# Leaving a loop of data-dependent length: fewer idle turns, a last tile in halves, and its sums tile by tile

## The chip, the cores and the metric

The kernel runs on one core of a Trainium2 chip. The metric is the device time of one execution in microseconds (us), the median of several runs. In what follows PE is the matrix engine (TensorE), DVE the vector engine, ACT the scalar engine, POOL is GpSimd, and SP the engine that only issues transfers. Each engine runs its own program; they wait for each other through semaphores.

## The reference, cut to what matters

The reference is one inference step of a small encoder layer, for 1024 prompt tokens and 64 sample tokens. The part of it that the change touches is the mixture of experts and the end of the layer:

```python
def trunk_layer(x, c, lp, pool_hist, k_hist, v_hist):
    ...
    h = (rmsnorm(x, norm_gains[2]) * (1 + sc_f) + sh_f).reshape(B * T, D)
    ffn = routed_moe(h, w_router, router_bias, w_gate, w_up, w_down) + swiglu(h, ws_gate, ws_up, ws_down)
    x = x + gt_f * rmsnorm(ffn.reshape(B, T, D), norm_gains[3])
```

Each of the 1088 tokens goes to 6 of 64 experts. An expert is `(silu(h @ wg) * (h @ wu)) @ wd` with widths 1024, 256 and 1024. The six results are weighted and added to the result of a shared expert; the sum of each token is then scaled by the inverse root of its mean square, by a gain, and added to `x`.

## The kernel before, in words

The tokens of each expert are cut into tiles of at most 128 (`P`). How many tiles there are depends on the routing, which the program computes itself: every expert has at least one, so tiles 0 to 62 are sure; the loop covers possible tiles from 63 up to 118. The number of the last one is read into a register `last` on each engine. Here it is 82.

`tiles` (line 597) writes the loop for PE, ACT, DVE and POOL alike. The sure tiles run in pairs (odd, even), because buffers alternate. The possible ones run in seven groups of eight: a group that begins behind `last` is skipped by one test, and in a group that begins before it each tile has a test of its own (`eng.If(i <= last)`). Nothing leaves the loop early: all seven groups are turned. `last_tile` (line 611) writes a step twice, for an even and an odd last tile, because its buffers differ.

The work on a tile is a pipeline over several passes. In the pass for tile i:

- PE (`tile`, behind line 2072): `act_t(i - 1)` transposes the activation of the tile before, `expert_in(i)` multiplies by gate and up weights, `x_t(i + 1)` transposes the tokens of the next tile (eight transposes, line 2027), `expert_out(i - 1)` makes the second projection of the tile before. That is four matmuls of 512 columns into PSUM bank 2 (the left half, line 2047, full precision) and six into bank 3 (the right half, in three rounded passes, lines 1779 to 1781). Behind the loop follow `act_t(last)` and `expert_out(last)`.
- ACT: SiLU, copies, `y_of(i - 1)` (line 1220), which scales both banks by the tokens' weights into a buffer `yw`, then `at_copy(i)` (lines 1202 and 1203), which copies the transposed activation into `aT` and its rounded part `aTh`. Behind the loop `y_of(last)`.
- DVE: products, rounding rests (`aTl`, line 1682), the columns of indices (`slot_columns`, lines 1641 and 1642) that scaling and scatter need. Behind the loop `slot_columns(last)`.
- POOL: `gather` (line 897) of tokens, and `scatter_add` (lines 901 to 908), which adds `yw` to the sums `y_acc` in DRAM by an indirect transfer, left half and right half each with its own semaphore `added[h]`. A half of a tile is issued when the same half of the tile before has landed.

Behind the last scatter the sums come back. When `added[0]` is complete SP loads the left halves of all nine row tiles (line 794); when `added[1]` is complete ACT loads the nine right halves (line 1249). Then ACT squares tiles in four groups (`LAST_GROUPS`, line 1255) and takes roots (line 1261), DVE scales (line 1712) and adds the old rows (line 1716), and SP and POOL store.

Of the kernel before, what the change touches and what calls it, by code (L numbers as in the profile page):

```python
# [31 lines left out]
ACT = mybir.ActivationFunctionType  # L32
AX = mybir.AxisListType

P = 128
D = 1024
# [3 lines left out]
NT = -(-N // P)  # L40
ROWS = [min(P, N - P * t) for t in range(NT)]
# [12 lines left out]
KF = DE // P  # L54
# [1 line left out]
EPS = 1e-6  # L56

MAX_TILES = -(-(N * TOPK + NE * P) // P)
GROUPS, GROUP = 7, 8
AHEAD = 3  # L60
assert NE - 1 + GROUPS * GROUP >= MAX_TILES and GROUP % 2 == 0 and NE % 2 == 0
TAB = P
CAP = NT * P
assert MAX_TILES + AHEAD + 1 <= TAB
# [20 lines left out]
def build(nc, x_prompt, x_sample, c_prompt, c_sample, state_pool, cache_k, cache_v, w_ada, b_ada,  # L85
# [3 lines left out]
    with ExitStack() as ctx:  # L89
# [3 lines left out]
        def sem(name):  # L93
            return ctx.enter_context(nc.semaphore(name))
# [126 lines left out]
        def y_t(t):  # L221
            return at((3 * WSLOT + D * t) % BIG, D)
# [80 lines left out]
        def bank(b):  # L303
            return ps[:, b, :]
# [21 lines left out]
        hlo_s = sem("hlo_s")  # L326
        mrow_s = sem("mrow_s")
        mcol_mm = sem("mcol_mm")
        x_in = [sem(f"x_in{t}") for t in range(NT)]
        w_out_s = sem("w_out_s")  # L330
        stg_t = sem("stg_t")
# [258 lines left out]


        BY_DMA = (0, 2, 4)

        def loads_of(t):
            return 4 if t in BY_DMA else 5

        def tiles(eng, tile, last):


            with eng.Fori(0, NE // 2 - 1) as p:  # L600
                tile(p * 2 + 1, 1)
                tile(p * 2 + 2, 0)
            with eng.Fori(0, GROUPS) as g:
                with eng.If(g * GROUP + (NE - 1) <= last):
                    with eng.Fori(0, GROUP // 2) as p:
                        for odd in (1, 0):
                            i = g * GROUP + p * 2 + (NE - odd)
                            with eng.If(i <= last):
                                tile(i, odd)

        def last_tile(eng, last, step):

            for odd in range(2):
                with eng.If((last & 1) == odd):
                    step(last, odd)
# [5 lines left out]
        def _(sp):  # L621
# [168 lines left out]
                    sp.dma_start(x1_t(t)[0:ROWS[t], :], x1_rows[P * t:P * t + ROWS[t], :]).then_inc(x_in[t], 16)  # L790
            last = sp.value_load(lasti[0:1, NE - 1:NE], min_val=NE - 1, max_val=MAX_TILES - 1)
            sp.wait_ge(added[0], 16 * (last + 3))
            for t in range(NT):
                sp.dma_start(y_t(t)[0:ROWS[t], HALF[0]], y_acc[0][P * t:P * t + ROWS[t], :]).then_inc(x_in[t], 16)
            summed = [t for t in range(NT) if t not in BY_DMA]
            for n, t in enumerate(summed):
                sp.wait_ge(fin_s, n + 1)
# [7 lines left out]
        def _(pool):  # L805
# [92 lines left out]
                                        in_offset=bass.IndirectOffsetOnAxis(ap=idxg[b][:, 0:1], axis=0),  # L898
                                        bounds_check=row_bound, oob_is_err=False).then_inc(gathered[b], 16)

            def scatter_add(i, b):
                pool.wait_ge(yw_s, i + 2)
                for h in range(2):
                    pool.wait_ge(added[h], 16 * (i + 2))
                    pool.sem_inc(pool_turn, 1)
                    pool.indirect_dma_start(out=y_acc[h], out_offset=bass.IndirectOffsetOnAxis(ap=idxs[b][:, 0:1], axis=0),  # L906
                                            in_=yw[b][:, HALF[h]], in_offset=None, bounds_check=row_bound, oob_is_err=False,
                                            compute_op=ALU.add).then_inc(added[h], 16)
# [25 lines left out]
                gather(i + AHEAD, 1 - odd)  # L934
                scatter_add(i - 1, 1 - odd)
            tiles(pool, tile, last)
            last_tile(pool, last, scatter_add)

            for b in range(3):
                pool.wait_ge(x1_st[b], 16 * (NT // 3))  # L940
# [6 lines left out]
        def _(act):  # L947
# [294 lines left out]
                at_copy(i)  # L1242
                round_next_down(i)
            tiles(act, tile, last)
            last_tile(act, last, y_of)

            act.wait_ge(added[1], 16 * (last + 3))
            for t in range(NT):
                act.dma_start(y_t(t)[0:ROWS[t], HALF[1]], y_acc[1][P * t:P * t + ROWS[t], :]).then_inc(x_in[t], 16)

            for g, (t0, t1) in enumerate(LAST_GROUPS):
# [468 lines left out]
        def _(pe):  # L1720
# [300 lines left out]
            def expert(i):  # L2021
                return pe.value_load(etab[0:1, bass.ds(i, 1)], min_val=0, max_val=NE - 1)
# [12 lines left out]
            def act_t(i):  # L2035
                pe.wait_ge(act_s, i + 1)
                for k in range(KF):
                    ins = pe.transpose(bank(5)[:, P * k:P * (k + 1)], act_m[:, P * k:P * (k + 1)], ident[:, :])
                ins.then_inc(at_mm, 1)

            def expert_out(i, e):
                pe.wait_ge(yw_s, i + 1)
                pe.wait_ge(dn_ready, e + 1)
                pe.wait_ge(aeh_s, i + 1)
                down = raw_of(e, 2).rearrange("p (k n) -> p k n", k=KF)
                for k in range(KF):
                    pe.matmul(bank(2), aT[:, k, :], down[:, k, 0:D - DN3], start=(k == 0), stop=(k == KF - 1))  # L2047
                pe.wait_ge(lo_dn, e + 1)
                pe.wait_ge(ael_s, i + 1)
                for k in range(KF):  # L2050
                    ins = passes(bank(3), aTh[:, k, :], aTl[:, k, :], right(hi_of(e, 2))[:, k, :], right(lo_of(e, 2))[:, k, :],
                                 k == 0, k == KF - 1)
                ins.then_inc(dn_mm, 1)
# [10 lines left out]
            def tile(i, odd):  # L2064
                e_out, e_in = expert(i - 1), expert(i)
                act_t(i - 1)
                expert_in(i, e_in)
                x_t(i + 1, 1 - odd)
                expert_out(i - 1, e_out)
            tiles(pe, tile, last)  # L2070
            act_t(last)
            expert_out(last, expert(last))


# [29 lines left out]
```

## Time and profile before

| | |
|---|---|
| median of 3 runs | 1409.87 us (1409.01 to 1411.11) |
| profiled execution | 1406.14 us, span 1404.4 us |
| PE busy | 1290.4 us (92%) |
| DVE, ACT, POOL busy | 840.4, 758.9, 528.6 us |
| scatters (two halves per tile) | 166, so 83 tiles, 0 to 82 |
| granted TensorE clock, mean | 0.968 of full speed |

The span is the time from the first to the last instruction of the profiled execution; its own time lies 1.74 us above. An engine is busy while it executes; branches, register steps and the issue of transfers are not counted. In the rows below an engine's name with a q behind it (DVEq, PEldq, SPq) stands for its sequencer, which reads the program and hands instructions on: its branches and register steps are listed there. PEld is PE's loading of weights. "issue" is time in which the engine waited for nothing that the profile shows. A granted clock of 1.00 is 2.4 GHz, 0.50 is 1.2 GHz.

### The profile page before, as it was taken

The numbers are of one execution on the slowest core, as the hardware profiler recorded it, in microseconds if no ns is written. First come the engines' busy times: TensorE is split into PE (matmuls) and PEld (weight loads), VectorE is DVE, ScalarE is ACT, GpSimd is POOL, SyncE is SP. The second block draws the span as 40 slices with busy tenths as digits, with TensorE's granted clock in tenths as the row PEclk, the third lists the DMA queues.
The fourth block names the chain that finished last, engine by engine and source line by source line (L and its number), as shares of the span: only waits on it lengthen the run. The fifth ranks groups of instructions, "written<-read, shape, count | busy, mean of one in ns | idle before, by whom it ended". The sixth has DMA issues, their size and how long they took to land.

```text
span 1404.4 us, 26841 instructions
## 1 busy us (share of the span) xinstructions
PE 1290.4 (92%) x6022; PEld 932.8 (66%) x6023; DVE 840.4 (60%) x1406; ACT 758.9 (54%) x1107; POOL 528.6 (38%) x366
## 2 busy tenths in 40 slices
PE   4999989999989899999999999999999999999960
PEld 2778965445447677767777777767776777777740
DVE  3711638348886646666666766666656566676625
ACT  4511147344345256666666766656666566676623
POOL 1100000024666313544454454445454545444440
PEclk9899989999999999999999999999999999999985
DMA  9875051312214348999999999999999999899848
GB/s 362 275 220 182 18 173 73 136 75 90 91 68 135 137 137 290 305 319 307 298 322 296 305 304 323 302 305 308 299 300 327 292 286 305 292 297 318 279 114 255
DMA packets 117875, 334.25 MB, mean 238 GB/s; under 512 B 26125, under 2 KB 31345, under 8 KB 114508
## 3 DMA queue, kind: packets, MB, share of 16 engines
q1 hardware_dynamic: 77232, 274.63, 54.6%
q0 software_dynamic: 39088, 56.73, 18.4%
q10 hardware_dynamic: 1516, 2.39, 0.5%
q8 instruction: 21, 0.34, 0.1%
q14 instruction: 18, 0.15, 0.0%
HBM read 305.65 MB, written 62.35 MB: 262 GB/s over the span
## 4 chain that ended last, share of the span: by engine, by line
PE 40%; DMA 34%; DVE 8%; SPq 8%; issue 5%; ACT 3%; POOL 1%; DVEq 0%; ACTq 0%; POOLq 0%
DMA raw<-in_w_up_dram 29%; PE ps L1779 9%; PE ps L1781 8%; PE ps L1780 8%; SPq L694 4%; PE ps L2047 3%; PE ps L1896 3%; DMA arena<-in_w_ada_dram 3%; PE ps L2027 2%; DMA y_acc<-arena 2%; SPq L765 2%; SPq L763 1%; PE ps L1774 1%; POOL arena L876 1%; PE ps L1832 1%
## 5 line engine op out<-in xcount | busy, mean ns | idle before, releaser
L906 POOL DMA_INDIRECT y_acc<-arena,idxs x166 | 313.1, 1886 | 366.2 <-DMA y_acc<-arena,idxs 221.4
L569 DVE TENSOR_TENSOR lo_ring<-raw,hi_gate_up (+1 forms) x128 | 287.6, 2288 | 141.9 <-ACT hi_gate_up L1143 137.8
L1143 ACT ACTIVATE hi_gate_up<-raw (+1 forms) x128 | 238.1, 1909 | 91.1 <-SPq L779 63.9
L1779 PE MATMUL ps<-hi_gate_up,xTh 128*128 x664 | 266.3, 401 | 6.8 <-DVE xTl L1637 4.2
L1780 PE MATMUL ps<-lo_ring,xTh 128*128 x664 | 259.3, 390 | 0.0
L1781 PE MATMUL ps<-hi_gate_up,xTl 128*128 x664 | 259.2, 390 | 0.0
L2047 PE MATMUL ps<-raw,aT 128*128 x332 | 158.9, 601 | 4.3 <-ACT aTh L1203 3.8
L1779 PEld LDWEIGHTS ps<-hi_gate_up,xTh 128*128 128x128 f32 x664 | 124.7, 188 | 36.6 <-issue 13.1
L1781 PEld LDWEIGHTS ps<-hi_gate_up,xTl 128*128 128x128 f32 x664 | 124.7, 188 | 24.9
L1780 PEld LDWEIGHTS ps<-lo_ring,xTh 128*128 128x128 f32 x664 | 124.8, 188 | 24.8
L1896 PE MATMUL ps<-wo,hT 128*128 128x512 f32 (+1 forms) x288 | 129.7, 606 | 1.0 <-ACT hT L1070 1.0
L1637 DVE TENSOR_TENSOR xTl<-ps,xTh 128x1024 fp32r<-128x1024 f32 x84 | 102.6, 1222 | 46.1 <-ACT xTh L1162 45.7
L897 POOL DMA_INDIRECT arena<-h_rows,idxg x86 | 93.5, 1088 | 94.0 <-DVE idxg L1646 64.4
L1220 ACT ACTIVATE arena<-ps,wcol 128x1024 f32<-128x1024 f32 x83 | 91.3, 1100 | 58.6 <-DVE idxs L1642 45.7
L876 POOL TENSOR_TENSOR arena<-arena 128x1024 f32<-128x1024 f32 (+1 forms) x9 | 22.0, 2440 | 260.4 <-DVE arena L1506 260.4
L1162 ACT ACTIVATE xTh<-ps 128x1024 fp32r<-128x1024 f32 x84 | 86.2, 1026 | 32.0 <-PE ps L2027 32.0
L1669 DVE TENSOR_TENSOR lo_ring<-raw,hi_down (+1 forms) x64 | 78.5, 1226 | 38.6 <-ACT hi_down L1207 24.3
L1896 PEld LDWEIGHTS ps<-wo,hT 128*128 128x128 f32 (+1 forms) x288 | 53.0, 188 | 66.4 <-issue 65.2
L1779 PE MATMUL ps<-hi_down,aTh 128*128 x166 | 96.1, 579 | 0.0
L1238 ACT ACTIVATE arena<-ps 128x256 f32<-128x256 f32 x82 | 31.6, 386 | 114.6 <-PE ps L1781 114.6
L2047 PEld LDWEIGHTS ps<-raw,aT 128*128 128x128 f32 x332 | 57.1, 192 | 46.5 <-issue 46.3
L2027 PE MATMUL ps<-ident,arena 128*128 128x128 f32 x672 | 87.0, 272 | 1.0 <-DMA arena<-h_rows,idxg 1.0
(308 smaller groups left out, 2072.0 us busy)
## 6 DMA issues: line engine op xcount, KB each, us to landing
raw<-in_w_gate_dram SPq DMA_DIRECT2D x128, 512.0 KB, 5.8
raw<-in_w_up_dram SPq DMA_DIRECT2D x128, 512.0 KB, 8.5
raw<-in_w_down_dram SPq DMA_DIRECT2D x64, 1024.0 KB, 12.5
arena<-in_w_ada_dram SPq DMA_DIRECT2D x24, 1024.0 KB, 7.9
arena<-in_x_prompt_dram SPq DMA_DIRECT2D x16, 512.0 KB, 4.1
arena<-mod_rows SPq DMA_DIRECT2D x8, 512.0 KB, 19.5
out_dram<-arena SPq DMA_DIRECT2D x8, 512.0 KB, 3.2
h_rows<-arena SPq DMA_DIRECT2D x8, 512.0 KB, 2.6
```

The lines of the kernel that those rows point to most:

```text
L569: return eng.tensor_tensor(lo_of(e, m), raw_of(e, m), hi_of(e, m).bitcast(F32), ALU.subtract)
L897: pool.indirect_dma_start(out=xg[b], out_offset=None, in_=h2_rows, in_offset=bass.IndirectOffsetOnAxis(ap=idxg[b][:, 0:1], axis=0), bounds ...
L906: pool.indirect_dma_start(out=y_acc[h], out_offset=bass.IndirectOffsetOnAxis(ap=idxs[b][:, 0:1], axis=0), in_=yw[b][:, HALF[h]], in_offset ...
L1143: act.activation(hi_of(e, m), raw_of(e, m), ACT.Copy).then_inc(round_gu, 1)
L1220: act.activation(yw[b], pair(2), ACT.Copy, scale=wcol[b][:, 0:1]).then_inc(yw_s, 1)
L1637: dve.tensor_tensor(xTl, pair(6).rearrange("p (k n) -> p k n", k=KD), xTh.bitcast(F32), ALU.subtract)\
L1779: pe.matmul(out, at_h, w_h, start=first, stop=False)
L1780: pe.matmul(out, at_h, w_l, start=False, stop=False)
L1781: return pe.matmul(out, at_l, w_h, start=False, stop=last)
L1896: ins = pe.matmul(bank(2 * (t % 2) + half)[0:ROWS[t], :], hT[:, k, P * t:P * t + ROWS[t]], wo[:, k, 512 * half:512 * half + 512], start=(k ...
L2027: ins = pe.transpose(pair(6)[:, P * k:P * (k + 1)], xg[b][:, P * k:P * (k + 1)], ident[:, :])
L2047: pe.matmul(bank(2), aT[:, k, :], down[:, k, 0:D - DN3], start=(k == 0), stop=(k == KF - 1))
```

## The change

It has four parts. The possible tiles run in pairs through a near part of 24 tiles, with one test per pair and a second one inside it, and through a far part of 32 tiles, which one test skips as a whole. ACT scales the last tile by halves, the left one when a new semaphore count says that bank 2 is done, and POOL scatters each half when it is scaled. The sums of row tiles 0 to 2 are loaded as before; those of tiles 3 to 8 are loaded by SP alone, both halves of a tile one behind the other, when the right scatter has landed too, and ACT takes a root of no use ahead of its own loads. And PE makes eight transposes of the identity between `act_t(last)` and `expert_out(last)`.

```diff
-GROUPS, GROUP = 7, 8
+NEAR, FAR = 24, 32
...
+        left_mm = mcol_mm
+        LEFT0 = 1
...
+        FIRST = 3
...
-            with eng.Fori(0, GROUPS) as g:
-                with eng.If(g * GROUP + (NE - 1) <= last):
-                    with eng.Fori(0, GROUP // 2) as p:
-                        for odd in (1, 0):
-                            i = g * GROUP + p * 2 + (NE - odd)
-                            with eng.If(i <= last):
-                                tile(i, odd)
+            def two(i):
+                with eng.If(i <= last):
+                    tile(i, 1)
+                    with eng.If(i + 1 <= last):
+                        tile(i + 1, 0)
+
+            with eng.Fori(0, NEAR // 2) as p:
+                two(p * 2 + (NE - 1))
+            with eng.If(last >= NE - 1 + NEAR):
+                with eng.Fori(0, FAR // 2) as p:
+                    two(p * 2 + (NE - 1 + NEAR))
...
-            for t in range(NT):
+            for t in range(FIRST):
                 sp.dma_start(y_t(t)[0:ROWS[t], HALF[0]], y_acc[0][P * t:P * t + ROWS[t], :]).then_inc(x_in[t], 16)
+            sp.wait_ge(added[1], 16 * (last + 3))
+            for t in range(FIRST, NT):
+                for h in range(2):
+                    sp.dma_start(y_t(t)[0:ROWS[t], HALF[h]], y_acc[h][P * t:P * t + ROWS[t], :]).then_inc(x_in[t], 16)
...
-            def scatter_add(i, b):
+            def scatter_add(i, b, halves=False):
                 pool.wait_ge(yw_s, i + 2)
                 for h in range(2):
+                    if halves and h == 1:
+                        pool.wait_ge(yw_s, i + 3)
                     pool.wait_ge(added[h], 16 * (i + 2))
...
-            last_tile(act, last, y_of)
+
+            def y_of_last(i, b):
+                act.wait_ge(slot_col, i + 1)
+                for h, (done, n) in enumerate(((left_mm, LEFT0 + i + 1), (dn_mm, i + 1))):
+                    act.wait_ge(done, n)
+                    act.activation(yw[b][:, HALF[h]], bank(2 + h), ACT.Copy, scale=wcol[b][:, 0:1]).then_inc(yw_s, 1)
+            last_tile(act, last, y_of_last)
+            act.activation(r2[0:1, 0:1], ss2[0:1, 0:1], ACT.Sqrt)
 
             act.wait_ge(added[1], 16 * (last + 3))
-            for t in range(NT):
+            for t in range(FIRST):
                 act.dma_start(y_t(t)[0:ROWS[t], HALF[1]], y_acc[1][P * t:P * t + ROWS[t], :]).then_inc(x_in[t], 16)
...
             act_t(last)
+            pe.wait_ge(shy_s, NT)
+            for k in range(8):
+                pe.transpose(bank(k % 2)[:, 0:P], ident[:, :], ident[:, :])
             expert_out(last, expert(last))
```

How the program's instructions stand before and after shows at three places. The first is DVE's way out of the loop, from the end of the last tile body to the column of weights of the last tile. Before (L605 is the pair loop, L603 the group loop, L614 the test for odd or even):

```order
L605 REGISTER_ALU
L605 COMPARE_AND_BRANCH
L604 UNCONDITIONAL_BRANCH
L603 REGISTER_ALU
L603 COMPARE_AND_BRANCH
L1701 ISA
L614 REGISTER_ALU
L614 COMPARE_AND_BRANCH
L1641 ISA
L1641 COPY wcol<-maskb 128x1
```

Now, at the end of the near part (L612 is its loop, L614 the test that jumps over the far part):

```order
L612 REGISTER_ALU
L612 COMPARE_AND_BRANCH
L614 COMPARE_AND_BRANCH
L615 UNCONDITIONAL_BRANCH
L615 ISA
L607 COMPARE_AND_BRANCH
```

The group loop behind the pair loop is gone; in its place stands one test, and behind it the far part's loop, which is jumped over.

The second place is ACT behind the last tile, up to the first squares (`ss3` holds the sums of squares, `y_acc1` the right halves). Before:

```order
L1249 DMA arena<-y_acc1 128x512 x8
L1249 DMA arena<-y_acc1 64x512
L1255 ACTIVATE ps,ss3<-arena 128x1024
L1261 ACT_TABLE_LOAD
L1261 ACTIVATE r3<-ss3 128x1
```

Now:

```order
L1265 ACT_TABLE_LOAD
L1265 ACTIVATE r2<-ss2 1x1
L1267 ISA
L1269 DMA arena<-y_acc1 128x512 x3
L1275 ACTIVATE ps,ss3<-arena 128x1024
L1281 ACTIVATE r3<-ss3 128x1
```

The load of the table of roots moved from behind the first squares to ahead of the loads, and six of nine loads left ACT.

The third is SP, from its register for `last` to the stores. Now (before, nine loads of `y_acc0` stood here in a row):

```order
L801 DMA arena<-y_acc0 128x512 x3
L805 DMA arena<-y_acc0 128x512
L805 DMA arena<-y_acc1 128x512
L805 DMA arena<-y_acc0 128x512
L805 DMA arena<-y_acc1 128x512
```

The left halves of tiles 3 to 8 moved behind SP's new wait, each followed by its right half.

## Rows read from the trace of the kernel before

**Rows 1.** The page's first line.

```profile
span 1404.4 us, 26841 instructions
```

**Rows 2.** Timeline of the last tiles: start us, us, engine, line, operation [idle before].

```profile
1347.12 1.88 PE L2047 MATMUL ps<-raw,aT 128*128 x4
...
1350.49 1.11 ACT L1220 ACTIVATE arena<-ps,wcol 128x1024 f32<-128x1024 f32 x1 [2.15 <-PE ps L1781]
...
1352.25 0.64 PE L2038 MATMUL ps<-ident,arena 128*128 128x128 f32 x2 [1.86 <-issue]
1352.47 1.58 POOL L906 DMA_INDIRECT y_acc<-arena,idxs  x1 [0.90 <-ACT arena L1220]
1352.93 0.38 ACT L1202 ACTIVATE aT<-ps 128x256 f32<-128x256 f32 x1 [1.33 <-PE ps L2038]
1353.21 0.38 ACT L1203 ACTIVATE aTh<-ps 128x256 fp32r<-128x256 f32 x1
...
1353.94 3.78 PE L2047 MATMUL ps<-raw,aT 128*128 x4 [1.04 <-ACT aTh L1203]
1354.35 1.55 POOL L906 DMA_INDIRECT y_acc<-arena,idxs  x1 [0.31 <-issue]
...
1363.50 1.54 POOL L906 DMA_INDIRECT y_acc<-arena,idxs  x1 [7.61 <-ACT arena L1220]
```

**Rows 3.** Busy time by stretch: us, PE PEld DVE ACT POOL, PEclk, DMA, GB/s.

```profile
1352.25:1354.00 1.75, 0.70 (x3) 0.31 (x3) 0.38 (x1) 0.66 (x2) 1.53 (x1) 0.53 0.01 0
```

**Rows 4.** Chain of waits to the end: start us, us, what.

```profile
1355.44 0.04 DVEq L605
...
1357.75 0.04 DVEq L603
...
1360.75 0.07 DVEq L1701
...
1365.35 5.09 DMA y_acc<-arena,idxs
1370.46 6.49 DMA arena<-y_acc
...
1378.14 1.28 ACT L1261
...
1382.53 1.29 DVE arena L1712
...
1399.80 1.22 DVE arena L1716
```

**Rows 5.** Branches by line on PE: ns min/median/max, first to last start us.

```profile
L605 PEldq ALU_OP  x1: 36/36/36, 1308.1 to 1308.1; - x1
L2022 PEldq FUSED_REGOPS  x4: 42/102/173, 1309.4 to 1310.6; - x4
...
L605 PEldq COMPARE_BRANCH  x1: 219/219/219, 1328.0 to 1328.0; - x1
L2022 PEldq FUSED_REGOPS  x4: 42/102/173, 1328.6 to 1330.2; - x4
...
L605 PEldq ALU_OP  x3: 36/36/36, 1346.3 to 1348.6; - x3
L603 PEldq COMPARE_BRANCH  x5: 76/208/214, 1349.0 to 1352.0; - x5
```

**Rows 6.** Timeline of PE where tile 79 begins.

```profile
1310.96 0.43 PE L2038 MATMUL ps<-ident,arena 128*128 128x128 f32 x2 [0.76 <-issue]
```

**Rows 7.** First loads of sums: queue, count, KB, median us to landing.

```profile
arena<-y_acc SPq DMA_DIRECT2D x2, 256.0 KB, 4.4
...
arena<-y_acc ACTq DMA_DIRECT2D x1, 256.0 KB, 6.5
```

**Rows 8.** Instruction queue: packets, MB, share, in the page and from 1168 to 1180.

```profile
q14 instruction: 18, 0.15, 0.0%
...
q14 instruction: 2, 0.02, 0.4%
```

More of the change, by code:

```diff
@@ L58 @@
 MAX_TILES = -(-(N * TOPK + NE * P) // P)
-GROUPS, GROUP = 7, 8
+NEAR, FAR = 24, 32
 AHEAD = 3
-assert NE - 1 + GROUPS * GROUP >= MAX_TILES and GROUP % 2 == 0 and NE % 2 == 0
+assert NE - 1 + NEAR + FAR >= MAX_TILES and NEAR % 2 == FAR % 2 == 0 and NE % 2 == 0
 TAB = P
@@ L936, in _ @@
             tiles(pool, tile, last)
-            last_tile(pool, last, scatter_add)
+            last_tile(pool, last, lambda i, b: scatter_add(i, b, True))
             for b in range(3):
@@ L2046, in expert_out @@
                 for k in range(KF):
-                    pe.matmul(bank(2), aT[:, k, :], down[:, k, 0:D - DN3], start=(k == 0), stop=(k == KF - 1))
+                    ins = pe.matmul(bank(2), aT[:, k, :], down[:, k, 0:D - DN3], start=(k == 0), stop=(k == KF - 1))
+                ins.then_inc(left_mm, 1)
                 pe.wait_ge(lo_dn, e + 1)
```

## The prediction

> **What bounds the kernel now.** The profiled execution took 1406.14 us, 1404.4 us of it span [rows 1]. It stands 3.73 us under the median of the runs, 1409.87 us (1409.01 to 1411.11), so I work out a difference in the profile and take it from the median. 0.2% is 2.8 us, about what a measurement of this kernel can tell from no change.
>
> The change touches three places of one stretch: the turns of the loop over possible tiles (63 to 82 here: 83 tiles run, numbers 0 to 82), the way from the last of them to the last scatter, and the sums behind it. I read the timeline of the last two tiles first [rows 2], then the chain of waits to the end [rows 4]. The reader is to see that almost nothing is busy there: PE ends tile 81's second projection at 1350.39 us and idles 1.86 us for nothing but its own program; its clock has then fallen to half (0.53, the 1.2 GHz level) [rows 3], and the same four left-half matmuls that took 1.88 us take 3.78. On the chain stand DVE's branches, 1355.44 to 1360.75 us, then ACT's scaling, POOL's two scatters with 5.09 us of landing, 6.49 us until the first tile of sums is there, and DVE without a break from 1382.53 us.
>
> **Loop turns.** A group's end costs PE's sequencer 1.3 us (1308.1 to 1309.4), a pair's end 0.6 us (1328.0 to 1328.6) [rows 5]. Usually PE still has matmuls queued; at tile 79 it had not and stood 0.76 us [rows 6]. The change has no groups, so 79 becomes a pair's end: 0.7 us less taken. Bounds: 0, if the cover held anyway, and 1.3, the whole turn. Tile 63 keeps its entry and at 71 nothing stood still: 0.
>
> **Leaving the loop.** Before, tile 82 is second in its group's second pair: two pairs are turned with two false tests each, then four groups with one. On DVE that is 1355.44 to 1360.75, 5.3 us, of which the four group turns take 3.0, 0.75 each [rows 4]. After, there are two turns with one test each and one test for the far part. Priced as group turns, with 0.36 for the loop-back that starts them (half a turn, an estimate), that is 0.36 + 2 x 0.75, less the last loop-back not taken, plus 0.26 for the test: 1.9 us, 3.4 saved. PE's sequencer needs 1346.3 to 1352.0 for the same, 5.7 us [rows 5]; at 2.0 us it is through by 1348.3, before PE ends at 1350.39. So act_t(82) starts at once, not at 1352.25.
>
> **The last tile.** ACT scales tile 81 from 1350.49 to 1351.60, unmoved, and only then copies aT: 1351.6 instead of 1352.93, aTh 0.28 later and 0.38 long, done at 1352.26, not 1353.59 [rows 2]. That is 1.33 gained. The eight transposes fill PE's wait before it: act_t takes about 0.4, they 1.0 at full clock (half the 0.64 us for two at half clock, four times, bounds it at 1.3); PE is done by 1352.1. The wait for shy_s was met long before. The cover gone, they cost what sticks out, as in the warm-up rival. The second projection starts at 1352.26 + 0.35 and, at full clock, lasts 3.3 as tile 81's did (1347.12 to 1350.39): done at 1355.9, its left half at 1354.4.
>
> DVE's columns of slots, which ended last, end 1.33 + 3.4 earlier: 1361.5 becomes 1356.8. They bind, not PE. ACT then scales left and right; a half is between 0.55 (half of 1.11) and 1.11, done at worst at 1357.9 and 1359.0. POOL starts 0.87 after ACT (1351.60 to 1352.47).
>
> What is late next is **tile 81's right scatter**, which nothing here moves: issued at 1354.35, landing 5.09 later, and tile 82's right half waits for that: 1359.44 + 0.87 = 1360.3. The left half's issue must precede by 1.85 (1363.50 to 1365.35), at 1358.45; ready at 0.6 per half by 1358.3. So the right scatter starts at 1360.3 instead of 1365.35 and lands at 1365.4 instead of 1370.46: **5.1 us**. Bounds: 5.3 if the landing came sooner; if the exit cost what it did, the columns would come at 1360.15, the right scatter at 1363.6, gain 1.8.
>
> **The sums.** Before, 9 left halves are issued on SP when the left scatter has landed, 9 right halves on ACT when the right has. The first right half, issued at once, still lands 6.5 us after issue behind the left ones; the first left half took 4.4 [rows 7]. After, only three left halves are ahead, and SP's first load of tile 3 starts together with ACT's first right half. Bounds for its gain: 0 and 6.5 - 4.4 = 2.1. I take the middle, 1.1: loads of 256 KB issued at the same moment land together, but one or two are still in front. The later loads have slack: SP's twelve follow one another without a wait, and DVE uses eight tiles in the 18.5 us behind 1382.53, 2.3 each.
>
> The table load of 1.28 us behind the first squares [rows 4] moves into the scatter's flight. DVE's small step that ran beside it comes into the open: I take 0.9, bounds 0.6 and 1.28. From 1382.53 DVE multiplies and adds without a break to the last sum at 1399.80, so what its start gains the end gains. ACT's six issues fewer lie before its wait for data and are worth 0. **2.0 us**, between 0.6 and 3.4.
>
> **Sum:** 0.7 + 5.1 + 2.0 = 7.8. The profile would be 1398.3, the median **1402.1 us**.
>
> **Rivals.**
>
> *Loads served by turns (faster).* The first right half shares only with one queue and lands in 4.4 as the first left one did: the sums gain 3.0, all 8.8, 1401.1 us. Against it: 6.5 us with just this mix of two queues. The Trainium skill, "DMA: Bandwidth & Descriptors", section "Queues, rings and completion order", says that each DMA engine takes its queues round-robin, a packet from each. By that rule ACT's lone load would not stand behind SP's, and the sums would gain 3.0; the 6.5 us of the trace speak against it. Chance 0.2.
>
> *The exit is not shorter.* If the time hung on the jumps' distance, not their number, the gain is 0.7 + 1.8 + 2.0 = 4.5: 1405.4 us. Against it: the repeated turns have even prices, 0.75 each. Chance 0.08.
>
> *The warm-up does not do what it says.* If the clock falls all the same, the eight take some 2 us and hold PE to about 1352.9, the second projection takes 5.9 us (1353.94 to 1359.8) and ends at 1358.8; the right half is scaled by 1359.9 at most and could go at 1360.8, half a microsecond after the other scatter's turn: 1402.1 to 1402.6. It lies within the forecast.
>
> *Slower: code fetched at every turn.* The near part is a new loop, and behind it lie two more tile bodies that are jumped over. If it lay so that each pass over a pair had to fetch instructions, ten passes would each stall. There is no such stall in the trace; bounds are 0 and the dearest turn seen, 1.3 us: 13 - 7.8 = 5.2 us slower, 1415.1. It decides from 0.8 us per pass on. Against it: of the 18 fetches of one instruction queue the last two come between 1168 and 1180 us, behind tile 63's entry [rows 8], and none of either queue later, with most of the possible tiles still to come. The Trainium skill, "Runtime: NRT & Kernel Launch", section "Instruction fetch mechanics", says that a taken branch to code outside the part held on chip waits for a fetch; the trace shows none for a loop of this length, and no run so far jumps this far. Chance 0.04.
>
> **How the numbers follow.** The forecast has 0.65, turns 0.2, the exit 0.08, fetches 0.04; 0.03 is for no gain that can be measured. Low end: 1.3 + 5.3 + 3.4 = 10.0, 1399.9, less 1 for the spread of three runs: 1398.9. High end: the exit's 1405.4 and half a microsecond of spread, 1405.9. Under 1 in 10 lies above (fetches, no gain), about 1 in 10 below. Faster by over 0.2% (under 1407.05): 0.91. Within: 0.05. Slower: 0.04.
>
> **What would show it.** Right: no idle time on issue on PE between tile 81 and 82; a granted clock of 1.0 through the second projection; five to seven branch rows on DVE; the last right scatter released by tile 81's landing, about 6 us behind tile 81's; one table load ahead of the loads of sums; first squares some 5.4 us behind the last landing, and 10 us from it to DVE's unbroken run. Wrong: columns of slots still last before the scaling (the exit is mis-sized); the right scatter released by ACT; a first right half that lands in under 5 or over 6 us; instruction fetches among tiles 63 to 82, or longer steps from pair to pair.

## The result, and the profile after

| | before | changed | ratio, 95% interval |
|---|---|---|---|
| first timing, 20 runs of each | 1407.52 us (1402.59 to 1416.91) | 1402.85 us (1393.49 to 1408.62) | 0.9949 (0.9932 to 0.9967) |
| second timing, 23 and 12 runs | 1408.70 us (1399.60 to 1420.33) | 1402.08 us (1392.56 to 1407.06) | 0.9952 (0.9924 to 0.9981) |
| profiled execution | 1406.14 us, span 1404.4 | 1394.77 us, span 1393.0 | |
| granted clock, mean | 0.968 | 0.971 | |

On 1409.87 us the first ratio is 7.2 us (4.7 to 9.6), forecast 7.8. By the medians alone the gain is 4.67 us in the first timing and 6.62 in the second; the runs of one kernel spread over 14 to 21 us. The two profiled spans differ by more, 11.4 us. To see where, I cut the end of each span at four marks: the last eight token transposes on PE, the landing of the last scatter, DVE's product for row tile 1, the end. **A**, **B** and **C** are the stretches between them.

| | ahead of A | A | B | C |
|---|---|---|---|---|
| before | 1346.25 | 24.21 | 12.07 | 21.87 |
| changed | 1342.19 | 18.84 | 10.12 | 21.85 |
| difference | -4.06 | -5.37 | -1.95 | -0.02 |
| forecast | -0.7 | -5.1 | -2.0 | 0 |

A begins at these rows, before and changed:

```profile
1346.25 1.03 PE L2027 MATMUL ps<-ident,arena 128*128 128x128 f32 x8
```

```profile
1342.19 1.03 PE L2047 MATMUL ps<-ident,arena 128*128 128x128 f32 x8
```

The end of the program did what was forecast. The 4.06 us ahead of A are not a gain of the change: at tile 62, where both kernels have run the same code, the changed one was already 6.1 us ahead (1142.91 against 1149.04; in all thirteen profiles of this document this place lies between 1142.91 and 1154.62). Over the possible tiles it lost 2.1 of that again; whether the new loop has a part in that loss, these runs can't tell.

First the way out of the loop, in the timeline of the changed kernel (start us, us, engine, line, operation, in brackets the idle time before and what ended it); it answers to [rows 2].

```profile
1346.17 0.38 PE L2058 MATMUL ps<-ident,arena 128*128 128x128 f32 x2
1346.39 1.04 PE L2095 MATMUL ps<-ident 128*128 128x128 f32 x8
1348.44 1.98 PE L2067 MATMUL ps<-raw,aT 128*128 x4 [1.01 <-ACT aTh L1216]
...
1350.40 1.55 POOL L919 DMA_INDIRECT y_acc<-arena,idxs  x1 [0.31 <-issue]
...
1351.98 0.15 DVE L1661 COPY wcol<-maskb 128x1 f32 x1 [3.43 <-DMA y_acc<-arena,idxs]
...
1352.38 1.27 ACT L1263 ACTIVATE arena<-ps,wcol 128x512 f32<-128x512 f32 x2 [4.28 <-DVE idxs L1662]
...
1353.99 1.54 POOL L919 DMA_INDIRECT y_acc<-arena,idxs  x1 [2.04 <-DMA y_acc<-arena,idxs]
...
1356.26 1.54 POOL L919 DMA_INDIRECT y_acc<-arena,idxs  x1 [0.73 <-issue]
```

PE has no idle time ahead of tile 82's transposes, where it had 1.86 us. DVE's column of weights starts 3.43 us behind its last work, 7.15 before:

```profile
1361.19 0.15 DVE L1641 COPY wcol<-maskb 128x1 f32 x1 [7.15 <-issue]
```

ACT still waits for DVE's columns (4.28). But POOL's last left scatter now waits for a landing (2.04), and so does the right one, though its bracket says "issue": the chain of waits of the changed kernel (start us, us, what), which answers to [rows 4], shows it.

```profile
1350.40 5.10 DMA y_acc<-arena,idxs
1356.26 4.77 DMA y_acc<-arena,idxs
1361.93 7.32 DMA arena<-y_acc
1371.15 1.30 DVE arena L1732
```

Tile 81's right scatter lands at 1355.50, tile 82's starts 0.76 later, 5.86 us behind tile 81's; it was 11.00 us behind before. The clock answers to [rows 3] (us, busy time of PE, PEld, DVE, ACT, POOL, granted clock, DMA share, GB/s): 1.00 in both stretches.

```profile
1346.30:1348.40 2.10, 1.13 (x11) 0.89 (x9) 0.27 (x1) 1.66 (x3) 1.07 (x1) 1.00 0.08 10
1348.40:1351.80 3.40, 3.36 (x10) 1.81 (x10) 0.15 (x1) 0.00 (x0) 2.98 (x2) 1.00 0.36 40
```

Then the sums. In ACT's timeline the table load stands inside the scatter's flight, and the first squares come 4.82 us behind ACT's first load, where the right half took 6.5 [rows 7]. Tiles 1 and 2 now wait for data themselves, 0.47 and 0.27 us.

```profile
1353.66 1.28 ACT L1265 ACT_TABLE_LOAD   x1
...
1361.05 1.34 ACTq L1269 DMA_DIRECT2D arena<-y_acc  x3
1365.87 1.03 ACT L1275 ACTIVATE ps<-arena 128x1024 f32<-128x1024 f32 x1 [10.71 <-DMA arena<-y_acc]
...
1367.91 1.03 ACT L1275 ACTIVATE ps<-arena 128x1024 f32<-128x1024 f32 x1 [0.47 <-DMA arena<-y_acc]
...
1369.33 1.03 ACT L1275 ACTIVATE ps<-arena 128x1024 f32<-128x1024 f32 x1 [0.27 <-DMA arena<-y_acc]
```

Last, tile 79, where 0.7 us were to go: PE's timeline shows the same idle time as [rows 6], 0.75 us. Earlier in the possible tiles ACT stands 4.50 us until SP tells it that an expert's weights are there; DVE's rests follow from that, and PE loses 1.0 and 2.5 us in the two steps around it (10.65 and 12.17 us where a step takes 9.66).

```profile
1257.00 3.72 ACT L1156 ACTIVATE hi_gate_up<-raw  x2 [4.50 <-SPq L786]
...
1307.09 0.43 PE L2058 MATMUL ps<-ident,arena 128*128 128x128 f32 x2 [0.75 <-issue]
```

### The profile page after: what moved, and what is told of

Read it like the earlier page. It is cut to its first block, busy times and chain, and to the rows that moved or that the text cites. A ratio compares the mean times of both kernels' runs of the same rounds, so it can differ in the third digit from the quotient of the medians.

```text
span 1393.0 us, 26574 instructions
## 1 busy us (share of the span) xinstructions
PE 1285.8 (92%) x6030; PEld 933.8 (67%) x6031; DVE 840.7 (60%) x1406; ACT 760.4 (55%) x1109; POOL 538.0 (39%) x366
## 4 chain that ended last, share of the span: by engine, by line
DMA 43%; PE 28%; SPq 10%; DVE 9%; issue 5%; ACT 3%; POOL 1%; ACTq 0%; DVEq 0%; POOLq 0%
DMA raw<-in_w_up_dram 37%; PE ps L1799 6%; PE ps L1801 6%; PE ps L1800 6%; SPq L701 5%; PE ps L1916 3%; DMA arena<-in_w_ada_dram 3%; SPq L770 2%; SPq L772 2%; DMA y_acc<-arena 2%; PE ps L2067 1%; DMA y_acc<-arena,idxs 1%; PE ps L1794 1%; POOL arena L887 1%; ACT arena L1064 1%
## 5 line engine op out<-in xcount | busy, mean ns | idle before, releaser
L919 POOL DMA_INDIRECT y_acc<-arena,idxs x166 | 318.1, 1916 | 337.6 <-DMA y_acc<-arena,idxs 178.7
L908 POOL DMA_INDIRECT arena<-h_rows,idxg x86 | 97.7, 1136 | 101.0 <-DVE idxg L1666 71.8
L2047 PEld LDWEIGHTS ps<-ident,arena 128*128 128x128 f32 x672 | 78.2, 140 | 12.0 <-DMA arena<-h_rows,idxg 1.1
```

The source lines that it names most:

```text
L908: pool.indirect_dma_start(out=xg[b], out_offset=None, in_=h2_rows, in_offset=bass.IndirectOffsetOnAxis(ap=idxg[b][:, 0:1], axis=0), bounds ...
L2047: ins = pe.transpose(pair(6)[:, P * k:P * (k + 1)], xg[b][:, P * k:P * (k + 1)], ident[:, :])
```

## The experiments

The whole time of one execution moves by several us with the weights that come late ahead of A. So the stretches A, B and C carry the verdicts, from one profiled execution each. The changed kernel was profiled twice: A came out 0.51 us apart, B 0.22 and C 0.04, and differences of that size are not told apart here. "First squares" is counted from the last scatter's landing. All of them in one table:

| kernel | A | first squares | B | C |
|---|---|---|---|---|
| before | 24.21 | 6.50 | 12.07 | 21.87 |
| changed | 18.84 | 4.84 | 10.12 | 21.85 |
| changed, again | 18.33 | 5.10 | 9.90 | 21.89 |
| loop alone | 19.31 | 6.30 | 11.86 | 21.80 |
| all but the loop | 23.53 | 5.37 | 10.18 | 21.88 |
| without the eight transposes | 18.30 | 5.17 | 9.96 | 21.90 |
| without the halves | 18.82 | 5.56 | 10.15 | 21.82 |
| old order of loads | 18.87 | 6.60 | 11.99 | 21.85 |
| without the early root | 19.22 | 5.86 | 11.42 | 21.82 |
| one queue of loads | 18.70 | 4.69 | 9.15 | 21.82 |
| loads held back | 18.93 | 3.82 | 8.28 | 27.13 |
| all pairs near | 38.74 | 5.99 | 10.45 | 21.84 |
| one queue, three groups | 18.42 | 4.22 | 8.46 | 21.77 |

**The loop alone, put into the kernel before.**

```diff
-            with eng.Fori(0, GROUPS) as g:
-                with eng.If(g * GROUP + (NE - 1) <= last):
...
+            with eng.Fori(0, NEAR // 2) as p:
+                two(p * 2 + (NE - 1))
+            with eng.If(last >= NE - 1 + NEAR):
+                with eng.Fori(0, FAR // 2) as p:
+                    two(p * 2 + (NE - 1 + NEAR))
```

> Before, with the new loop alone: the last tile is scaled whole, no transposes of the identity, loads and table as before. Three stretches are read in every profile: A from the start of the last eight token transposes to the landing of the last scatter (24.2 us before, 18.8 after), B from there to DVE's product for row tile 1 (12.1 and 10.1), C from there to the end (21.9 in both). Theory (the way out of the loop is what A gained; tile 81's scatter then binds): A is 19.0 to 19.5 if the clock stays at 1.0 through the second projection, about 20.9 if it falls, since then the whole scaling waits for PE; B 12.1. Rival (halves and warm-up carry the gain): A stays over 22. Time under the kernel before by 3 to 5 us by the theory, by under 2 by the rival.

Measured: 1404.74 us (1401.48 to 1412.92, 12 runs), ratio 0.9988 (0.9962 to 1.0015); A 19.31, B 11.86. In POOL's timeline tile 81's right scatter starts at 1357.44; tile 82's left and right:

```profile
1361.32 1.54 POOL L910 DMA_INDIRECT y_acc<-arena,idxs  x1 [2.34 <-ACT arena L1224]
1363.87 1.54 POOL L910 DMA_INDIRECT y_acc<-arena,idxs  x1 [1.00 <-DMA y_acc<-arena,idxs]
```

The landing of tile 81's right scatter releases the right one, with no halves and no warm-up. The loop brings 4.90 of the 5.37 us in A, and that scatter alone took 5.66 us to land here, 0.56 more than in the changed kernel, as the chain of waits has it:

```profile
1357.44 5.66 DMA y_acc<-arena,idxs
```

The theory holds. The whole time can't tell it from before.

**All but the loop** (the reverse edit, in the changed kernel).

> The change without its loop: groups of eight as before; halves, transposes, loads and table kept. Theory: the columns of slots end last as before and only the halves gain half a microsecond: A 23.5 to 24, B 10.1; time about 2.5 us under the kernel before. Rival (halves and warm-up carry the gain): A under 21.5, B 10.1, time 4.5 us or more under it.

Measured: 1409.67 us (1404.61 to 1417.19, 12 runs), ratio 1.0008 (0.9982 to 1.0035); A 23.53, B 10.18, as the theory had it. The expected 2.5 us stand in the stretches (55.59 from A to C, where before had 58.15) and lie at the edge of what the time's interval allows. PE's timeline:

```profile
1356.01 0.64 PE L2054 MATMUL ps<-ident,arena 128*128 128x128 f32 x2 [1.86 <-issue]
1356.45 1.91 PE L2091 MATMUL ps<-ident 128*128 128x128 f32 x8
1358.16 2.56 PE L2063 MATMUL ps<-raw,aT 128*128 x4
```

and DVE's and POOL's:

```profile
1364.98 0.15 DVE L1657 COPY wcol<-maskb 128x1 f32 x1 [7.17 <-issue]
...
1366.94 1.54 POOL L915 DMA_INDIRECT y_acc<-arena,idxs  x1 [7.29 <-ACT arena L1259]
1368.79 1.54 POOL L915 DMA_INDIRECT y_acc<-arena,idxs  x1 [0.30 <-issue]
```

The columns come 7.17 us behind DVE's last rest, 3.43 with the new loop. The clock is at half through the eight transposes (1.91 us for what took 1.04) and comes back within the four matmuls behind them (2.56, between 1.98 and the 3.78 of [rows 2]). So the warm-up does something after an idle PE, but PE is done by 1362.1 and the columns come 2.9 us later.

**Without the eight transposes.**

```diff
-            pe.wait_ge(shy_s, NT)
-            for k in range(8):
-                pe.transpose(bank(k % 2)[:, 0:P], ident[:, :], ident[:, :])
```

> The change without the eight transposes. Theory (slots' columns bind the left half, tile 81's landing the right one): A 18.8 within 0.4 whether the clock falls or not. Rival (the clock is on the path): granted clock near 0.5 in the second projection and A 20 to 21.5.

Measured: 1402.72 us, A 18.30, B 9.96. PE stands 1.88 us, the next four matmuls still take 1.98, and the stretches of the idle time and of the second projection have a granted clock of 1.00:

```profile
1357.08 1.98 PE L2067 MATMUL ps<-raw,aT 128*128 x4 [1.88 <-ACT aTh L1216]
```

```profile
1355.00:1357.00 2.00, 0.20 (x2) 0.00 (x0) 0.23 (x1) 1.66 (x3) 1.07 (x1) 1.00 0.03 0
1357.00:1360.60 3.60, 3.35 (x10) 1.81 (x10) 0.20 (x1) 0.00 (x0) 3.13 (x2) 1.00 0.36 43
```

A lies 0.1 us under the stated 18.4 to 19.2. The transposes are worth nothing that shows here, neither on the path nor for the clock, which didn't fall without them; so this run does not tell what a fallen clock would have cost.

**Without the halves.**

```diff
-            last_tile(pool, last, lambda i, b: scatter_add(i, b, True))
+            last_tile(pool, last, scatter_add)
...
-            last_tile(act, last, y_of_last)
+            last_tile(act, last, y_of)
```

> The change with the last tile scaled whole and both halves released together; transposes kept. Theory: with PE done early the whole scaling is late by half a microsecond for the left half and in time for the right: A 18.8 to 19.3. Rival (the halves carry the gain): A 20.5 or more.

Measured: 1402.11 us, A 18.82: the same. POOL's timeline, tile 82's left and right:

```profile
1360.61 1.54 POOL L919 DMA_INDIRECT y_acc<-arena,idxs  x1 [2.34 <-ACT arena L1233]
1362.78 1.54 POOL L919 DMA_INDIRECT y_acc<-arena,idxs  x1 [0.63 <-issue]
```

The left scatter now waits for the scaling. The right one starts 6.06 us behind tile 81's; it would have been free 0.3 us behind the end of the left one, and stands 0.63 because tile 81's landing is complete only at 1362.01, by the trace's semaphore counts, 0.77 ahead of the start. So scaling by halves hurries a scatter that has to wait anyway. The margin is thin: with a landing a few tenths shorter the whole scaling would have come last.

**The order of loads of before, in the changed kernel.**

```diff
-            for t in range(FIRST):
+            for t in range(NT):
                 sp.dma_start(y_t(t)[0:ROWS[t], HALF[0]], ...
-            sp.wait_ge(added[1], 16 * (last + 3))
-            for t in range(FIRST, NT):
...
-            for t in range(FIRST):
+            for t in range(NT):
                 act.dma_start(y_t(t)[0:ROWS[t], HALF[1]], ...
```

> The changed kernel with the order of loads of before (nine left halves on SP, nine right halves on ACT); the early root stays. Read: first squares behind the last landing, and stretch B (last scatter's landing to DVE's product for row tile 1; 12.07 us before, 10.12 after). Theory (the order of loads is what brings the first right half sooner, the root's table is a separate term): first squares back at 6.2 to 6.6 us, no table load behind them, B 10.7 to 11.0. Rival (the order is worth nothing, all of the gain in B is the table): first squares at 4.8 to 5.6, B 10.0 to 10.3.

Measured: 1401.68 us, first squares at 6.60, B 11.99. Both missed B. In ACT's timeline the table load is gone from between the squares, and in its place tile 2's squares wait for their right half:

```profile
1365.46 5.80 ACTq L1265 DMA_DIRECT2D arena<-y_acc  x9
1372.06 1.03 ACT L1271 ACTIVATE ps<-arena 128x1024 f32<-128x1024 f32 x1 [12.50 <-DMA arena<-y_acc]
...
1375.64 1.03 ACT L1271 ACTIVATE ps<-arena 128x1024 f32<-128x1024 f32 x1 [0.96 <-DMA arena<-y_acc]
```

With the old order the early root is worth nothing that shows (B 12.07 and 11.86 without it): it uncovers a load. The order of loads carries the gain in B, and the early root only counts on top of it.

**Without the early root.**

```diff
-            act.activation(r2[0:1, 0:1], ss2[0:1, 0:1], ACT.Sqrt)
```

> The changed kernel without the early root, so the table load of 1.28 us stands behind the first squares again. Theory as predicted (0.9 us on the path): B about 11.0. Rival (the third right half's landing, on which the second group of squares waited 0.15 to 0.32 us in every run with the new loads, hides part of it): first squares at 4.8 to 5.6, the second group starts without a wait, B 10.4 to 10.8.

Measured: 1400.45 us, B 11.42, above both. The first squares came late, at 5.86; from them to the product it is 5.56 us, as in before (5.57), with the table load in full between:

```profile
1371.39 1.28 ACT L1280 ACT_TABLE_LOAD   x1
```

With early root and new loads the same way took 5.28, 4.80, 4.81, 4.79, 4.59 and 4.46 us, 4.79 on average. So the root is worth 0.77 us (0.3 to 1.1), counted from the first squares, and how much depends on when the right halves of tiles 1 and 2 land: 1.1 in the run in which ACT waits for neither (4.46), 0.3 in the changed kernel's first profile, where it waits 0.74 for both. In B itself the difference is larger, 11.42 against 10.13 on average, as the first squares were late too.

**One queue of loads.**

```diff
+            for t in range(FIRST):
+                sp.dma_start(y_t(t)[0:ROWS[t], HALF[1]], ...
             for t in range(FIRST, NT):
...
-            for t in range(FIRST):
-                act.dma_start(y_t(t)[0:ROWS[t], HALF[1]], ...
```

> The changed kernel with all loads on SP: the three right halves stand ahead of tile 3's loads in one queue, ACT issues none. Theory (what delays the first right half is the loads issued at the same moment on the other queue): the right halves land like SP's left ones, 3.7 to 4.4 us after issue, first squares at 4.0 to 4.6 us, no wait before the third squares, B 8.3 to 8.9. Rival (a load waits for the bytes ahead in its own queue, and two queues share by turns): the first right half behind three left ones lands no sooner than on ACT, 4.8 to 5.6, and B is 9.9 or more.

Measured: 1402.93 us, first squares at 4.69, no wait ahead of the third squares, B 9.15. ACT's timeline, the first and the third squares:

```profile
1373.82 1.03 ACT L1274 ACTIVATE ps<-arena 128x1024 f32<-128x1024 f32 x1 [10.43 <-DMA arena<-y_acc]
...
1376.46 1.03 ACT L1274 ACTIVATE ps<-arena 128x1024 f32<-128x1024 f32 x1
```

It lies between the two: loads behind in the same queue delay the right halves less (4.69 here, 4.22 in the last run of this section) than the other queue's did (4.84 to 5.99). Whether the rest above the theory comes from the three left halves ahead or from the twelve loads behind, this run can't tell.

**Loads held back.**

```diff
             sp.wait_ge(added[1], 16 * (last + 3))
+            for t in range(FIRST):
+                sp.wait_ge(x_in[t], 16 * loads_of(t))
             for t in range(FIRST, NT):
```

> The changed kernel with SP holding the loads of tiles 3 to 8 until tiles 0 to 2 are complete. Nothing else is then in flight with the three right halves on ACT. Theory (contention of simultaneous loads): they land 3.7 to 4.4 us after issue, B 8.4 to 8.9, and the delay comes back as DVE waits for tiles 3 to 5, so that B and C together save under 1 us or lose. Rival (the first right half's landing is the latency of ACT's queue itself): 4.8 us or more, B 9.9 or more.

Measured: 1398.36 us, first squares at 3.82, B 8.28 (a tenth under the theory's range), but C 27.13. ACT's timeline shows where it comes back: ahead of the squares of tiles 3 to 7 it waits five times, here the three longest (tiles 4, 6 and 7) behind the first squares.

```profile
1365.01 1.03 ACT L1277 ACTIVATE ps<-arena 128x1024 f32<-128x1024 f32 x1 [9.78 <-DMA arena<-y_acc]
...
1372.74 1.03 ACT L1277 ACTIVATE ps<-arena 128x1024 f32<-128x1024 f32 x1 [1.65 <-DMA arena<-y_acc]
...
1378.02 1.03 ACT L1277 ACTIVATE ps<-arena 128x1024 f32<-128x1024 f32 x1 [2.30 <-DMA arena<-y_acc]
...
1382.79 1.03 ACT L1277 ACTIVATE ps<-arena 128x1024 f32<-128x1024 f32 x1 [3.62 <-DMA arena<-y_acc]
```

Behind three left halves issued 2.1 us before, and with nothing but its own two neighbours after it, the first right half lands in 3.82 us; the theory of contention holds, and what the 4.84 to 6.60 us of the other runs with two queues have above that goes with what else is in flight. B and C together are 35.41 us, 3.44 more than in the changed kernel.

**All pairs in the near part.**

```diff
-NEAR, FAR = 24, 32
+NEAR, FAR = 56, 0
...
-            with eng.If(last >= NE - 1 + NEAR):
-                with eng.Fori(0, FAR // 2) as p:
-                    two(p * 2 + (NE - 1 + NEAR))
```

> The changed kernel with all 28 pairs in the near part and no far part: after the last tile 18 pairs are turned with a false test instead of two, and no test jumps over the far part. Read: DVE's idle time ahead of the last tile's column of weights (3.43 us in every run of the new loop, 7.17 with the old one), and stretch A (last token transposes to the last scatter's landing; 18.84). Theory (the exit costs its number of turns, 0.72 to 0.75 us each): 16 turns more, less 0.26 for the test, idle 14.5 to 15.5 us; the columns then bind, A 29.0 to 30.5. Rival (what costs is the jump over code, so without the far part the exit is no longer): idle 3 to 4 us, A 18.3 to 19.5.

Measured: 1425.67 us, A 38.74. The rival falls: without any jump over code the exit is longer, by its number of turns. But A is 8 us above the theory too, though DVE's idle time, 14.43, is a little under it. PE's and DVE's timelines:

```profile
1366.72 0.68 PE L2055 MATMUL ps<-ident,arena 128*128 128x128 f32 x2 [9.71 <-issue]
...
1368.13 0.42 DVE L1699 TENSOR_TENSOR aTl<-ps,aTh 128x256 fp32r<-128x256 f32 x1 [11.73 <-ACT aTh L1213]
1382.99 0.15 DVE L1658 COPY wcol<-maskb 128x1 f32 x1 [14.43 <-issue]
```

The exit is paid twice, one behind the other: PE turns its pairs before it transposes tile 82's activation, and DVE, which waits for that (11.73), turns its own only then. Against the run without the new loop PE's idle time is 7.85 longer (9.71 against 1.86) and DVE's 7.26 (14.43 against 7.17), 15.11 together; the columns of A moved by 15.15 (from the token transposes to the left scatter, 16.93 there, 32.08 here). One false turn takes DVE 0.71 us (18 from 1369.7 to 1382.4) and PE 0.75 (13 from 1356.7 to 1366.4), by the rows of the loop's line from 1356 us on (ns min/median/max, first to last start us):

```profile
L612 DVEq ALU_OP  x19: 40/40/47, 1369.7 to 1382.4; - x19
...
L612 PEldq ALU_OP  x14: 36/36/36, 1356.7 to 1366.4; - x14
```

**One queue and three groups.** The experiments point at the loads, and C's rows at the roots, between which DVE stands; both edits together, timed beside the changed kernel:

```diff
-        LAST_GROUPS = [(0, 1), (1, 3), (3, 6), (6, NT)]
+        LAST_GROUPS = [(0, 2), (2, 5), (5, NT)]
```

> The changed kernel with one queue of loads, the three right halves ahead of tile 3 (as in the run before with one queue: B 9.15), and three groups of squares and roots, tiles 0 to 1, 2 to 4 and 5 to 8, instead of four. Theory: DVE starts the product of tile 0 later but goes from it to tile 1 without a root between, so B (last scatter's landing to the product of tile 1) is 8.7 to 9.1 and C stays 21.8; with A as in the other runs the time is about 1 us under the changed kernel's. Rival (the second group of three squares is late): DVE waits over 0.3 us for the third product's root, C over 22.2, and nothing is left.

> The changed kernel once more, beside the run above on the same chip. Theory (the profiled times differ by late weights ahead of the possible tiles, the end is the same every time): A 18.3 to 19.3, B 9.9 to 10.9, C 21.8, the ratio to before 0.993 to 0.997. Rival (the end itself varies from run to run): A, B or C outside these.

Measured: 1401.84 us (1396.52 to 1405.95, 12 runs), ratio 0.9947 (0.9922 to 0.9972), the changed kernel beside it 1402.08, 0.9952 (0.9924 to 0.9981). The end is shorter: B and C are 30.23 us, where the changed kernel had 31.97 and 31.79. DVE's timeline runs the products of tiles 0 and 1 in one piece (B takes the second from the middle of it), and its later roots cost no more than the 0.27 us each that they did:

```profile
1376.69 2.48 DVE L1731 SCALAR_TENSOR_TENSOR arena<-arena,r 128x1024 f32<-128x1024 f32 x2
...
1380.78 0.18 DVE L1728 RECIPROCAL r<-r 128x3 f32<-128x3 f32 x1 [0.27 <-ACT r L1280]
```

The theory on the end holds in its mechanism (B is 0.24 under the stated 8.7, C as stated); 1.6 us are 0.11%, less than the time's intervals can tell. The changed kernel's own end came out as expected (18.33, 9.90, 21.89; B on the edge).

## Why the prediction was right

Forecast 1402.1 us (1398.9 to 1405.9), measured 1402.85 and 1402.08. That the number is met to a microsecond is in part luck: it was taken from a median of three runs, 1409.87, where twenty runs gave 1407.52, and by the medians 4.67 and 6.62 us were gained, not 7.8. The mechanism shows in the stretches: 7.32 us in A and B together, 7.1 forecast. Taken step by step:

**Leaving the loop: right, and the cause is shown.** 5.1 us were forecast for the last landing, 5.37 came. The turns were priced right (0.75 each; 0.71 and 0.75 in the long exit), DVE's exit was to save 3.4 and saved 3.7 (idle 3.43, where 7.15 stood). "What is late next is tile 81's right scatter" decides the whole term: in each of the ten runs with the new two-part loop A is 18.30 to 19.31, and its spread is that of two landings. The right scatter of tile 82 starts 5.58 to 6.52 us behind tile 81's, but always 0.76 or 0.77 behind that one's landing by the trace's semaphore counts, and A less the two landings is 8.96 to 8.99 in all ten. The gain of up to 5.91 us lies above the bound of 5.3 that the prediction gave this term: it took both landings at 5.09, and in these runs they were 4.82 to 5.76 and 4.37 to 4.77. The rival of the longer jump falls with the run that has none.

**The last tile: right that it is worth nothing by itself.** Halves and transposes were both left out of the sum, and with the new loop neither is worth anything that shows (A 18.82 and 18.30 without them). With the old loop the two together gave 0.68 us (24.21 to 23.53, one profile each). One sentence was wrong in its cause: the transposes were not needed to keep the clock. The list of what would show the prediction wrong named "columns of slots still last before the scaling", although the text had said that they bind; they do end last ahead of ACT (4.28 us), and the list was at fault.

**The sums: right in sum, the parts tied together.** 1.1 us for the first right half and 0.9 for the table. With the new order the first squares came at 4.84 to 5.99 us, 5.41 on average over seven runs, forecast 5.4; the profiled run of the changed kernel, at 4.84, falls under the bound of 5 that I had set as a miss, the second one, at 5.10, doesn't. The table is worth 0.77. But the two don't add: without the new order the root brings nothing, since ACT then waits for tile 2 instead. The middle between 4.4 and 6.5 was a guess between two rows, not a derivation; that the runs bear it out is luck.

**Loop turns: mis-sized.** 0.7 us at tile 79 were forecast, and the changed kernel stood there 0.75 us again. In the eleven runs that turn a pair there PE's idle time on issue was 0 three times, and otherwise 0.17 to 1.18, 0.56 on average over all eleven; with the old loop 0.76 and 1.13. That would be 0.4 us, less than its own spread, within the bounds of 0 and 1.3. What failed is the assumption that the turn is all that PE waits for. The turn did get shorter, 0.6 for 1.3 us, but it starts when DVE's rest for that tile is through, and in the changed kernel's profile that was half a microsecond later in its step: in that step ACT stood 2.17 us for an expert's weights, 1.69 before. From the first to the last possible tile PE needed 194.4 to 199.5 us with the new loop and 197.2 and 198.3 with the old one: what the loop brings there these runs can't tell.

**The rivals.** *Loads by turns* asked for 4.4 us; with another queue's loads issued at the same moment no run was under 4.84, without them it was 3.82. The rule of the Trainium skill, "DMA: Bandwidth & Descriptors", section "Queues, rings and completion order", that engines take their queues in turn, is not refuted by that, only the conclusion that a lone load would be spared: with twelve other loads beside it, it took 1.0 us and more longer. *The warm-up does not do what it says* had no occasion: the clock stayed at 1.00 with the transposes and without. *Code fetched at every turn* didn't come. The instruction queues of the changed kernel moved nothing from 1190 to 1340 us, and from 1340 to 1360, where the far part is jumped over, they moved this (queue, packets, MB, share):

```profile
q8 instruction: 1, 0.02, 0.4%
q14 instruction: 2, 0.02, 0.2%
```

All ten runs with a far part have three such packets there; the run without one has none at its end, and neither have the two with the old loop. So the jump does fetch code, but it leaves little room for a stall: sixteen turns more brought DVE's idle time from 3.43 to 14.43 us, 11.00, where at 0.71 each they would take 11.4; an estimate of 0.4 us is left for the test and the jump together. That a taken branch out of the part on chip waits for a fetch (the Trainium skill, "Runtime: NRT & Kernel Launch", section "Instruction fetch mechanics") agrees with these three packets; that it costs time is shown by no run here.

## What to carry to other kernels

A shorter step gains until the next release in its way, so look for that one first: here a single earlier transfer's landing set the end of the stretch, and of three edits aimed at the same stretch one earned nearly all of its 5 us. A loop exit that every engine runs is paid once per engine along the dependency chain, not once, when each waits for the one before it to be out (here by PE and by DVE). When the whole time moves by 10 us between executions for reasons ahead of the change, cut the trace at marks and compare the stretches; effects of 1 to 5 us stood out there, where the two profiles of one program differ by half a microsecond, and were invisible in most of the totals.

## What the runs showed of the hardware

- **Equal idle times, unequal clocks.** PE stood 1.86 us on its own program ahead of tile 82's transposes (before, and the run without the new loop), and the granted clock was 0.53 and 0.52 behind it. It stood 1.88 us behind the same transposes in two other runs (the loop alone, and without the eight transposes), and the clock stayed at 1.00. The length of one gap doesn't tell which; what does, these runs leave open.
- **What a landing costs depends on company.** Counted to the first squares, and with three or more left halves issued some 2 us ahead, the same load of 256 KB for row tile 0 took 3.82 us when only the two right halves of tiles 1 and 2 followed, 4.22 and 4.69 when twelve more followed in its own queue, 4.84 to 5.99 when another queue issued twelve from the same moment. It took 6.30 to 6.60 with the old order, where five to seven left halves were issued ahead of it and all the others of both queues behind.
- **A scatter's landing varies.** In the ten runs with the new two-part loop the right scatter of tile 81 took 4.82 to 5.76 us to land and that of tile 82 4.37 to 4.77, both 128 rows of 512 columns; the two in a row make the spread of A. It can take longer: tile 80's right scatter, a step earlier, took 7.67 us in the changed kernel.
